# Stick-breaking attention on one core: the sums of later keys as f32r products of a high and a low part

## The diff under test

The triangle and the ones are copied once into an f32r tile LATER. For each head ScalarE copies the masked decays into an f32r tile SPH (the high part), VectorE subtracts that from the decays into SPL (the low part), and every matmul of the sums is done twice, with SPH and with SPL, into the same accumulation. SPH and SPL exist once: ScalarE's copy for head h waits until the sums of head h-1 are done. The copy and the subtraction for head h+2 stand at the end of lap h on their engines, those for heads 0 and 1 ahead of the loop.

```diff
+        LATER = at("LATER", [2, P], g, F32R); g += size([2, P])
+        SPH = at("SPH", [CAUSAL], hi_at + size([SEQ]) + 2 * size([RV]), F32R)
+        SPL = at("SPL", [CAUSAL], hi_at + size([SEQ]) + 2 * size([RV]) + size([CAUSAL]), F32R)
...
             def sums(h):
-                pe.wait_ge(sp_ok, h + 1)
+                if h == 0:
+                    pe.wait_ge(later_ok, 2)
+                pe.wait_ge(sp_low, h + 1)
                 for i in range(4):
                     n = 4 * h + i
                     pe.wait_ge(lw_done, n - 1) if n >= 2 else pe.wait_ge(vp_evac, 4)
-                    last = nc.tensor.matmul(PS[1][:, i % 2, 0:LEN[i]], TRI[:], SP[h % 3][:, OFF[i]:OFF[i] + LEN[i]],
-                                            start=True, stop=(i == 3))
-                    for j in range(i + 1, 4):
-                        last = nc.tensor.matmul(PS[1][:, i % 2, (j - i) * P:LEN[i]], ONES[:],
-                                                SP[h % 3][:, OFF[j]:OFF[j] + LEN[j]], start=False, stop=(j == 3))
+                    for j in range(i, 4):
+                        for part in (SPH, SPL):
+                            last = nc.tensor.matmul(PS[1][:, i % 2, (j - i) * P:LEN[i]], LATER[:, min(j - i, 1), :],
+                                                    part[:, OFF[j]:OFF[j] + LEN[j]], start=(j == i and part is SPH),
+                                                    stop=(j == 3 and part is SPL))
                     last.then_inc(s_done, 1)
...
+            def high(h):
+                act.wait_ge(sp_ok, h + 1)
+                after(act, s_done, 4 * h)
+                nc.scalar.activation(SPH[:], SP[h % 3], ACT.Copy).then_inc(sp_high, 1)
...
             table(EXP_SET)
+            high(0)
             decay(1)
...
             weights(0)
+            high(1)
             for h in range(HEADS):
...
                 nc.scalar.activation(OHC[t][r:r + HD, :, 0:HP], halves(PS[2][r:r + HD, h % 2, 0:SEQ]),
                                      ACT.Copy).then_inc(oh_ready, 1)
+                if h + 2 < HEADS:
+                    high(h + 2)
...
+            def split_decay(h):
+                dve.wait_ge(sp_high, h + 1)
+                nc.vector.tensor_tensor(SPL[:], SP[h % 3], SPH[:].bitcast(F32), ALU.subtract).then_inc(sp_low, 1)
...
                     query_rows()
+                    dve.wait_ge(ident_ok, 3)
+                    nc.vector.tensor_copy(LATER[:, 0, :], TRI[:]).then_inc(later_ok, 1)
+                    nc.vector.tensor_copy(LATER[:, 1, :], ONES[:]).then_inc(later_ok, 1)
...
+            split_decay(0)
             log_weights(0)
             softplus(1)
+            split_decay(1)
             for h in range(HEADS):
...
                 low(h)
                 ada_evac("head", h)
+                if h + 2 < HEADS:
+                    split_decay(h + 2)
```

More of the change, by code:

```diff
@@ L452, in decoder_step @@
         e_done = sem("e_done"); l_done = sem("l_done"); sp_done = sem("sp_done"); sp_ok = sem("sp_ok")
+        later_ok = sem("later_ok"); sp_high = sem("sp_high"); sp_low = sem("sp_low")
         s_done = sem("s_done"); lw_done = sem("lw_done"); w_done = sem("w_done"); w_ok = sem("w_ok")
```

## The program it belongs to

```python
z = jnp.einsum('bqhd,bkhd->bhqk', qb, kb).astype(jnp.float32) * scale + bias
log_1m = jnp.where(mask, jax.nn.log_sigmoid(-z), 0.0)
log_w = jax.nn.log_sigmoid(z) + lax.cumsum(log_1m, axis=3, reverse=True) - log_1m
w = jnp.where(mask, jnp.exp(log_w), 0.0)
outs.append(jnp.einsum('bhqk,bkhd->bqhd', w.astype(vb.dtype), vb))
```

## The kernel as it stood

| what | value |
| --- | --- |
| median of 3 runs | 2695.47 us (2694.99 to 2695.55) |
| profiled execution, its own time | 2703.03 us |
| span of the profiled execution | 2701.4 us |
| TensorE matmul busy, weight load busy | 2539.8 us (94%), 2264.3 us (84%) |
| VectorE, ScalarE, GpSimd busy | 1160.7 us (43%), 995.3 us (37%), 126.0 us (5%) |
| chain that ended last, by engine | PE 81%, DVE 9%, ACT 7%, issue 2%, DMA 1% |
| granted TensorE clock, mean | 0.974 |

### Its profile

The page is one execution under the profiler, slowest core; times in us unless marked ns, Lnnn a source line. Parts: engine busy times, 40 slices in busy tenths (PEclk is TensorE's granted clock), DMA queues, the critical chain, the costliest instruction groups (busy, mean ns, idle before and its releaser), DMA issues.

```text
span 2701.4 us, 43680 instructions
## 1 busy us (share of the span) xinstructions
PE 2539.8 (94%) x18904; PEld 2264.3 (84%) x18904; DVE 1160.7 (43%) x1602; ACT 995.3 (37%) x1354; POOL 126.0 (5%) x268
## 2 busy tenths in 40 slices
PE   5999998999978999998899999799999998899997
PEld 4999998865678999988899999776666897899997
DVE  4333235634455332245533335655554545533335
ACT  4322235526555222245422235523222445422233
POOL 0000000112100000000000000001212100000000
PEclk9999999999988999999999999999999999999999
DMA  6554234793534554473445334444444444443234
GB/s 244 178 150 143 81 123 152 233 202 125 158 109 127 157 156 149 148 221 126 143 154 151 116 119 152 156 144 139 156 152 149 136 134 133 140 130 90 90 119 150
DMA packets 113698, 394.03 MB, mean 146 GB/s; under 512 B 22746, under 2 KB 22874, under 8 KB 113122
## 3 DMA queue, kind: packets, MB, share of 16 engines
q1 hardware_dynamic: 77986, 269.54, 32.2%
q10 hardware_dynamic: 19584, 69.21, 8.2%
q0 software_dynamic: 15936, 52.47, 6.0%
HBM read 367.77 MB, written 23.41 MB: 145 GB/s over the span
## 4 chain that ended last, share of the span: by engine, by line
PE 81%; DVE 9%; ACT 7%; issue 2%; DMA 1%; SPq 0%; ACTq 0%; POOL 0%; POOLq 0%; DVEq 0%
PE PS L1721 63%; DVE WL L1940 3%; PE PS L1177 3%; PE PS L1681 3%; ACT WH L1800 2%; ACT Y L1844 1%; PE PS L1130 1%; PE PS L1738 1%; PE PS L1096 1%; PE PS L1125 1%; DVE Y L2011 1%; PE PS L1084 1%; ACT L1820 1%; PE PS L603 1%; DVE X L2007 1%
## 5 line engine op out<-in xcount | busy, mean ns | idle before, releaser
L1940 DVE TENSOR_TENSOR WL<-RAW,WH 128x1024 fp32r<-128x1024 f32 (+1 forms) x446 | 587.4, 1318 | 880.7 <-ACT WH L1800 880.1
L1721 PE MATMUL PS<-HH,WH 128*128 128x260 f32 x3584 | 829.7, 292 | 79.2 <-DVE HL L2027 41.8
L1721 PE MATMUL PS<-HH,WL 128*128 128x260 f32 x3584 | 806.9, 286 | 0.0
L1721 PE MATMUL PS<-HL,WH 128*128 128x260 f32 x3520 | 790.6, 286 | 0.0
L1721 PEld LDWEIGHTS PS<-HH,WH 128*128 128x128 f32 x3584 | 593.9, 192 | 135.1 <-issue 91.0
L1800 ACT ACTIVATE WH<-RAW 128x1024 fp32r<-128x1024 f32 (+1 forms) x446 | 502.6, 1128 | 419.7 <-PE PS L1721 322.0
L1721 PEld LDWEIGHTS PS<-HH,WL 128*128 128x128 f32 x3584 | 596.2, 192 | 0.0
L1721 PEld LDWEIGHTS PS<-HL,WH 128*128 128x128 f32 x3520 | 584.4, 192 | 0.8 <-issue 0.2
L1721 PE MATMUL PS<-GH,WH 128*128 128x260 f32 x1408 | 363.0, 288 | 11.9 <-DVE WL L1940 11.9
L1721 PE MATMUL PS<-GL,WH 128*128 128x260 f32 x1408 | 358.0, 285 | 0.0
L1721 PE MATMUL PS<-GH,WL 128*128 128x260 f32 x1408 | 357.5, 285 | 0.0
(11 more groups left out here) (290 smaller groups left out, 2241.2 us busy)
## 6 DMA issues: line engine op xcount, KB each, us to landing
RAW<-in_w_in SPq DMA_DIRECT2D x212, 512.0 KB, 3.5
RAW<-in_w_out SPq DMA_DIRECT2D x104, 704.0 KB, 4.1
AW<-in_w_ada ACTq DMA_DIRECT2D x128, 512.0 KB, 3.6
RAW<-in_w_odd SPq DMA_DIRECT2D x60, 512.0 KB, 3.6
RAW<-in_w_odout SPq DMA_DIRECT2D x28, 512.0 KB, 3.6
RAW<-in_w_even SPq DMA_DIRECT2D x26, 512.0 KB, 3.8
AFIRST<-in_w_ada SPq DMA_DIRECT2D x4, 2048.0 KB, 20.2
RAW<-in_w_evout SPq DMA_DIRECT2D x16, 512.0 KB, 3.7
```

Source lines behind the costliest of these rows:

```text
L1721: last = nc.tensor.matmul(ps[:, x, 0:HT], w[:, at_ + k * P:at_ + (k + 1) * P], src[k0 + k][:, x, :], start=(begin and t == 0), stop=(end a ...
L1940: nc.vector.tensor_tensor(WL[:, at_:at_ + w], RAW[:, from_:from_ + w], WH[:, at_:at_ + w].bitcast(F32), ALU.subtract).then_inc(lo_done, 1)
```

## A guess before measuring

No single engine bounds the heads' loop; after the change a ring through VectorE and ScalarE sets all six laps. Laps add 4.2 us, last sums return 2.5, net 1.7, plus 1.3 for clock: 2698.5 us, 8 in 10 between 2693 and 2705.

## Timing with the edit

The kernel now needs 0.59% more time.

The median after the change is 2713.78 us (2706.51 to 2715.77, 5 runs), against 2695.47 us before (2694.99 to 2700.82, 5 runs). The ratio is 1.0059 with a 95% interval of 1.0042 to 1.0077: slower by 15.9 us (11.3 to 20.8), as 2695.47 x 0.0059. The loop of the heads is therefore read by itself.

A forecast was written before the change was run, and what follows sets the result against it.

The forecast's parts named there:

- a net of 1.7 us of work: Heads' loop of the even layer: 4.2 us more by the end of six laps, less 2.5 us from the last sums.
- 1.3 us for the clock: Heads' loop: added for stretches at half TensorE's clock, as TensorE idles more.
- a ring of VectorE's scores, ScalarE's functions, the copy and the subtraction: Heads' loop: scores 2.32, ScalarE's functions 8.48, copy 1.28, subtraction 1.49 us; with handoffs 13.7 us a lap.
- this ring also sets the even laps: Heavy laps: TensorE needs about 11 us, so the 13.7 us ring sets all six laps; TensorE's gain there becomes idle time.
- the sums of a head fall from 4.9 to 2.3 us: Each head's sums: two f32r passes, 5,120 columns, estimated at 2.3 us against 4.9 as f32; 2.5 us less TensorE.
- the last sums stand alone and give back 2.5 us: After the six laps: the last sums stand alone on the path, so their TensorE saving of 2.5 us counts.
- the first lap starts 2.8 us later: Ahead of the heads' loop: the first copy and subtraction delay the start of the six laps by 2.8 us.
- The costs of the two added operations: Per head at a lap's end: ScalarE's copy of 1,280 columns 1.28 us, VectorE's subtraction 1.49 us.
- Half clock in most laps: Slower end: head's output late to ScalarE, each lap 1.3 us longer, about 2706 us; slower by over 0.2% had 0.32.

## Looking back

### Why the prediction was wrong

Forecast was no change, 2698.5 us with a net of 1.7 us of work and 1.3 us for the clock; measured was a loss of 15.9 us (11.3 to 20.8). The main cause is the copy on ScalarE and the subtraction on VectorE that each head now needs, in series between one lap's end and the next lap's scores. With these two alone, and the sums as f32 products as before, the kernel was 0.67% slower (0.51 to 0.84), as slow as with the whole change (0.59%). With the two-pass products for every head, and copy and subtraction for the first head only, it took 1.0002 of the time before (0.9990 to 1.0014). So the split accounts for the loss, and no gain of the faster products shows.

A lap is one turn of the heads' loop, from VectorE's first score block to the next one's; even laps have more work for TensorE than odd ones. From the last products of the projection to the values of the last lap the profile has 12.4 us more than before, where the forecast had 3.0. Point by point:

- That the laps are a ring of VectorE's scores, ScalarE's functions, the copy and the subtraction, 13.7 us long: this held for the odd laps, 13.6, 13.5 and 13.6 us, where they had been 11.5, 12.0 and 10.2 us. They carry 7.0 us of the loss, and TensorE waits 3 to 5 us in each.
- That this ring also sets the even laps, at 13.7 us, because TensorE needs about 11 us there: this step failed, and with it the 1.3 us allowed for the clock. They took 15.6, 15.1 and 15.8 us, 5.3 us more together than the forecast had, with TensorE busy in all but 0.8 to 1.0 us. The sum was made with TensorE at 2.4 GHz; behind the waits of the odd laps products ran at 1.2 GHz. In lap 2 a product over 512 columns was followed by the next after 0.43 us (at 660.47) and one over 384 columns after 0.32 us (at 660.90); in lap 3 it was 0.24 and 0.17 us. From 687 to 694 us lap 4 was granted 0.51, which cost 3.4 us, an estimate from that clock; without it TensorE would have been done in 12.3 us, less than the ring. With the waits at the end of odd laps filled by idle products, the two even laps behind them fell to 14.4 and 14.6 us. The Trainium skill, "TensorE: Matmul & The Clock Gate", section "HAM oscillation — how this bites in real kernels", describes short bursts of products with waits between them that leave the array slow again at each burst; this trace agrees, with a granted clock of 0.75 to 0.81 in the even laps. Some half clock was there before the change too (0.80 and 0.89 in laps 0 and 2), so the even laps as a whole did not get longer (46.4 us, 47.0 before); they failed to give back what the forecast took from them.
- That the sums of a head fall from 4.9 to 2.3 us: mis-sized. In lap 3, at full clock, they took 3.3 us (674.31 to 677.6), in part since VectorE takes each block out of one of two halves of PSUM (0.69 us for the first) and TensorE waits for a free one, some 0.2 us ahead of each of the last two blocks; at half clock they took 5.3 to 5.4 us, more than the f32 ones at full clock. With the two-pass products alone TensorE's busy time in an odd lap fell by 1.2 to 1.4 us, not by 2.5.
- That the last sums stand alone and give back 2.5 us: they took 5.44 us instead of 4.86, a loss of 0.6 us, as they ran at half clock (0.50 from 716 to 720 us). With the values behind them the loss is 0.9 us.
- That the first lap starts 2.8 us later: it was 5.1 us. The subtraction for head 0 held its sums back by 3.2 us, these ran at half clock in 4.9 us, and the softplus of head 1, which stands behind them in VectorE's order, came on to the path with its mask, copy and subtraction.
- The costs of the two added operations were right: 1.27 and 1.49 us measured, 1.28 and 1.49 forecast. The Trainium skill, "VectorE: DVE Perf Modes", section "The TRN2 errata — SBUF-src ops pay a fixed extra latency per instruction", has (N+151)/0.96 ns for an f32 addition of N elements. For 1,280 that is an estimate of 1.49 us by that page; the trace agrees with 1.49 us.

Half clock in most laps had been named as the way to a slower end, with 2706 us, by a head's output that comes late to ScalarE and makes each lap 1.3 us longer. Half clock came in every even lap and in part of the last odd one, but not by that way: the odd laps kept to the ring's length, and it was TensorE's own work that filled the even ones. That the loss of the loop (12.4 us in the two profiles) is all that the runs measure (15.9 us) is not shown; the rest is within what single executions of one kernel differ by, 2693 to 2704 us in 23 runs of before.

### What to carry to other kernels

Splitting an operand to speed up TensorE bought nothing here in the laps that TensorE does not end, and the split's own operations belong in the sum first: follow the ring through all engines and ask which laps TensorE sets. Moving such an operation within a lap helps only if it leaves the ring: put behind the scores instead of ahead of them, the subtraction merely made the sums wait, at 1.0049 of the time before. And when a change makes TensorE wait more, reckon part of the next burst at 1.2 GHz, as for some 6 to 7 us near the start of each even lap here, and ask at that clock whether the saved work is still saved.

### What the runs showed of the hardware that was not expected

- TensorE's clock fell twice without a long wait ahead of it. The first two rows are from before the change (lap 1, then into lap 2), the others from after it (laps 4 and 5); columns as in the other tables:

```profile
640.00:655.40 15.40, 14.26 (x74) 7.95 (x65) 7.74 (x13) 8.33 (x7) 6.36 (x16) 1.00 0.78 267
655.40:660.00 4.60, 4.60 (x11) 2.59 (x12) 0.98 (x3) 4.07 (x4) 0.00 (x0) 0.63 0.05 20
...
687.00:694.00 7.00, 7.00 (x25) 6.25 (x26) 3.08 (x8) 5.21 (x5) 0.00 (x0) 0.51 0.02 8
694.00:704.30 10.30, 9.34 (x37) 3.90 (x36) 5.96 (x9) 4.42 (x5) 3.69 (x12) 1.00 0.16 39
704.30:707.70 3.40, 3.40 (x17) 3.40 (x15) 1.15 (x2) 3.35 (x3) 1.60 (x3) 0.51 0.82 253
```

  In the stretches granted 1.00 TensorE waited for 1.1 and 1.0 us in all, and yet half clock followed. So waits of 3 to 5 us are not the only thing that it follows, and why it came there is open. The mean of a lap (0.89 and 0.84 in these two) hides where the half clock lies; cut finely, it lies where equal products take nearly twice as long.
- With the waits filled, some 2.8 us of extra products in each of three odd laps left their length as it was (13.62, 13.50 and 13.63 us; 13.62, 13.51 and 13.63 without them), and the kernel ran 0.4% faster, of which the traces tie 3.0 us to the filling.
- An unchanged stretch of the kernel, from behind the loop to the next clearing of ACC, took 382.1 us before and 382.6 us after the change, with a granted clock of 0.91 in its first 20 us, and 374.8 and 375.9 us in two of the other profiles, with 1.00. A change of some microseconds ahead of such a stretch can't be judged from one span.
